# Five matmuls per weight tile instead of six: hi and lo of the activations side by side, three PSUM banks per unit

## The chip, the cores and the metric

The kernel runs on 1 core of one Trainium2 chip. The metric is the device time in microseconds (us) of one execution; for the kernel before it is the median of three runs. One profiled execution gives the trace that all rows below come from.

## The reference, cut to what matters

The program computes one inference step of a two-layer decoder trunk for 512 prompt tokens and 8 x 4 sample tokens, 544 token columns in all, with a model width of 1024. Nearly all of its work is matrix products in fp32. Layer 0 mixes a gated short convolution with sliding-window attention, layer 1 is a gated linear recurrence (HGRN2), and each is followed by a ConvFFN. Residuals and RMS norms stand around each part.

```python
def conv_ffn(xn, prev, w_up, conv_w, w_down):
    a, b = jnp.split(xn @ w_up, 2, axis=-1)
    a, new_prev = causal_dwconv(a, prev, conv_w)
    return (jax.nn.gelu(a) * b) @ w_down, new_prev

def run_trunk(...):
    for l in range(DEPTH):
        h = rms_norm(x, p['norm_mix_pre'][l])
        if l % 2 == 0:
            mix, c, kk, vv = mixer_ab(h, ..., p['w_in_ab'][j], ..., p['w_out_ab'][j])
        else:
            mix, S = mixer_c(h, hgrn_prev[j], p['w_in_c'][j], lbs[l], p['hgrn_norm_g'][j], p['w_out_c'][j])
        x = x + rms_norm(mix, p['norm_mix_post'][l])
        h = rms_norm(x, p['norm_ffn_pre'][l])
        fo, fs = conv_ffn(h, ffn_prev[l], p['w_ffn_up'][l], p['ffn_conv_w'][l], p['w_ffn_down'][l])
        x = x + rms_norm(fo, p['norm_ffn_post'][l])
```

D_FF is 2816, so w_up is 1024 x 5632 and w_down 2816 x 1024.

## The kernel before, in words

**Tiling.** Activations stand transposed: 128 features on the partitions, the 544 tokens along the free dimension. A weight tile is 128 x 128. A *unit* is one column block of a weight matrix, 8 weight tiles deep (11 in the down phases), and it gives one output tile of 128 features x 544 tokens. Two units of 11 add up to one output tile of a down phase. The phases run one after another: in_ab (18 units), out_ab (8), up0 (44), down0 (16), in_c (32), out_c (8), up1 (44), down1 (16).

**Three products for one.** An fp32 product is made of fp32r matmuls. Weights and activations are each split in a hi part (rounded to fp32r) and a lo part (what is left), and for each weight tile TensorE computes w_hi x hi, w_hi x lo and w_lo x hi. A PSUM bank holds 512 fp32 columns, so the 544 tokens are cut in two halves of 272: that is 3 x 2 = 6 matmuls of 272 columns per weight tile (`half`, L351 to L368), into the two banks of `acc[0]` (even units) or `acc[1]` (odd units).

**The engines.** SP loads the raw weights of unit n+4. ScalarE (ACT) rounds a half unit's weights to w_hi (`split`, L693), VectorE (DVE) subtracts to w_lo (`split`, L1036), and TensorE (PE) waits for `lo_ready`. The weights are split four half units ahead. There is no scheduler: each engine's queue is the order in which its function is written, and engines meet in semaphores. `half_done` counts the finished half units, `evac` the tiles taken out of PSUM; before unit u, PE waits until unit u-2 has been taken out.

**An up phase.** Two units make a *pair*: the even unit gives `a`, the odd unit gives `b` of one tile of g = gelu(conv(a)) * b. The `up` functions of ACT (L866) and DVE (L1267) go through four steps t = 0 to 3 for each pair, each of which starts with one `split`. Then, in the order of time for one pair:

- t = 1: DVE takes the even unit out of PSUM with the multiplication by rstd (L1281, into S[0]); ACT makes the first tap of the convolution (L880); POOL copies the sample columns (L1572 to L1576).
- t = 2: DVE adds the other taps (`conv`, L1053 to L1057); ACT computes gelu (L884); POOL multiplies it by rstd (L1631, `gate_ready`).
- t = 3: DVE takes the odd unit out with the multiplication by that gate (L1287, into S[3]); ACT rounds to g_hi (L890); DVE subtracts to g_lo (L1289).

The pairs run from 0 to 21; pairs 2 to 19 are in a hardware loop, pairs 0, 1, 20 and 21 are written out. Pair 0 is different: `first_pair` runs its two units interleaved while the normed tiles arrive, DVE copies both out (L1073), and `stats` (L401) multiplies the squares by ones for the norm.

**Out and down phases** take each output tile out with one copy (L1203). The last half unit of such a phase is computed by `last_half` (L375), one half of the tokens after the other.

## Time and profile before

| | us |
|---|---|
| median of 3 runs | 1489.02 (1487.93 to 1490.28) |
| the profiled execution's own time | 1488.02 |
| its span in the trace | 1486.2 |
| TensorE matmul busy | 1394.4 (94%) |
| VectorE busy | 867.9 (58%) |
| ScalarE busy | 557.0 (37%) |
| GpSimd busy | 318.5 (21%) |

The span runs from the first to the last instruction; the profiled execution's own time is 1.8 us longer, and the median of the runs 1.0 us above that. A busy TensorE says that matmuls are in its pipeline, not that it is at its peak: how long one really takes is the distance from its start to the next one's start. In a timeline row the first number is the start, the second how long the row's instructions took together (x2 is two of them), and the bracket at the end is the idle time of the engine before it and what ended that. Since a duration contains the pipeline's own depth, the next instruction of the same engine can start before the one ahead has ended.

### The profile page before, as it was taken

To read this page: it belongs to the slowest core of one execution; us is meant where nothing else is said; L and a number is where in the kernel's file an instruction comes from. 1 tells how busy PE (TensorE), PEld (TensorE's weight loads), DVE (VectorE), ACT (ScalarE), POOL (GpSimd) and SP (SyncE) were. 2 spreads that over 40 slices of the span, in tenths; PEclk is the share of its full clock that TensorE was granted. 3 is DMA by queue.
4 is the path that set the end of the run, shared out by engine and by line. 5 is a ranking of instruction groups with operands and counts; after the bars stand their busy time and mean duration, and the time that the engine had idled before them with its cause. 6 is when DMAs were issued, how large, how long until landed. Compare 5 with 4: busy or idle time off the path is not lost.

```text
span 1486.2 us, 27553 instructions
## 1 busy us (share of the span) xinstructions
PE 1394.4 (94%) x10588; PEld 1357.5 (91%) x10588; DVE 867.9 (58%) x1319; ACT 557.0 (37%) x1022; POOL 318.5 (21%) x405
## 2 busy tenths in 40 slices
PE   9899997999999999977999999989799999999995
PEld 8887896999999999967899898889699999999995
DVE  6356538665656522268877878864766566563224
ACT  5234334433333322235544444433443333332221
POOL 2123224111111100143222223221511111111002
PEclk9989998999999999989999999989899999999998
DMA  7311131222222322221222212112122222233211
GB/s 262 102 34 53 58 88 37 90 85 87 92 88 85 117 94 82 75 72 57 73 86 86 83 68 78 60 72 87 44 84 87 92 90 85 85 111 110 78 39 60
DMA packets 38526, 123.32 MB, mean 83 GB/s; under 512 B 4104, under 2 KB 9864, under 8 KB 38344
## 3 DMA queue, kind: packets, MB, share of 16 engines
q1 hardware_dynamic: 31888, 110.74, 23.0%
q10 hardware_dynamic: 6408, 11.38, 2.1%
q8 instruction: 38, 0.62, 0.2%
q0 software_dynamic: 176, 0.44, 0.1%
q14 instruction: 16, 0.13, 0.0%
HBM read 113.98 MB, written 8.57 MB: 82 GB/s over the span
## 4 chain that ended last, share of the span: by engine, by line
PE 76%; DVE 15%; issue 4%; ACT 3%; ACTq 1%; DMA 0%; DVEq 0%; POOL 0%; SPq 0%
PE acc L365 67%; DVE w_lo L1036 2%; PE aux L576 2%; DVE x L1237 2%; DVE mix L1232 1%; DVE lev L1334 1%; PE aux L613 1%; PE acc L383 1%; DVE v_s L1489 1%; DVE scratch L1440 1%; DVE h_lo L1044 1%; DVE lev L1328 1%; PE aux L487 1%; DVE c_E L1491 1%; PE aux L467 1%
## 5 line engine op out<-in xcount | busy, mean ns | idle before, releaser
L1036 DVE TENSOR_TENSOR w_lo<-raw,w_hi 128x512 fp32r<-128x512 f32 (+1 forms) x372 | 320.5, 864 | 401.3 <-ACT w_hi L693 400.4
L365 PE MATMUL acc<-h_hi,w_hi 128*128 128x272 f32 x2208 | 477.1, 298 | 35.8 <-DVE h_lo L1044 32.2
L365 PE MATMUL acc<-h_hi,w_lo 128*128 128x272 f32 x2208 | 464.8, 293 | 0.0
L365 PE MATMUL acc<-h_lo,w_hi 128*128 128x272 f32 x2208 | 463.9, 292 | 0.0
L365 PEld LDWEIGHTS acc<-h_hi,w_hi 128*128 128x128 f32 x2208 | 355.4, 193 | 46.8 <-issue 26.5
L693 ACT CAST w_hi<-raw 128x512 fp32r<-128x512 f32 (+1 forms) x372 | 238.4, 643 | 423.4 <-PE acc L365 410.1
L365 PEld LDWEIGHTS acc<-h_lo,w_hi 128*128 128x128 f32 x2208 | 355.9, 193 | 0.0
L365 PEld LDWEIGHTS acc<-h_hi,w_lo 128*128 128x128 f32 x2208 | 353.1, 193 | 0.0
L365 PE MATMUL acc<-g_hi,w_lo 128*128 128x272 f32 x684 | 141.6, 288 | 0.0
L365 PE MATMUL acc<-g_hi,w_hi 128*128 128x272 f32 x684 | 141.4, 288 | 0.0
L365 PE MATMUL acc<-g_lo,w_hi 128*128 128x272 f32 x684 | 141.0, 288 | 0.0
L365 PEld LDWEIGHTS acc<-g_hi,w_hi 128*128 128x128 f32 x684 | 107.6, 188 | 0.0
L365 PEld LDWEIGHTS acc<-g_lo,w_hi 128*128 128x128 f32 x684 | 107.5, 189 | 0.0
L365 PEld LDWEIGHTS acc<-g_hi,w_lo 128*128 128x128 f32 x684 | 106.7, 189 | 0.0
L1544 POOL TENSOR_TENSOR scratch<-scratch 128x544 f32<-128x544 f32 x40 | 60.0, 1499 | 211.6 <-ACT scratch L826 195.7
L1631 POOL TENSOR_TENSOR scratch<-scratch,rstd 128x544 f32<-128x544 f32 x44 | 60.0, 1363 | 169.1 <-ACT scratch L884 169.1
L884 ACT ACTIVATE scratch<-scratch 128x544 f32<-128x544 f32 x44 | 29.0, 659 | 112.2 <-DVE scratch L1057 112.2
L890 ACT CAST g_hi<-scratch 128x544 f32 (+1 forms) x44 | 28.5, 647 | 98.0 <-DVE scratch L1287 93.7
L1572 POOL COPY sp<-st_f 128x16 f32 (+1 forms) x44 | 8.8, 200 | 256.0 <-DVE scratch L1281 243.0
L880 ACT ACTIVATE scratch<-scratch,vec 128x544 f32<-128x544 f32 x44 | 33.0, 751 | 65.7 <-DVE scratch L1281 64.0
L1289 DVE TENSOR_TENSOR g_lo<-scratch,g_hi 128x544 f32 (+1 forms) x42 | 30.5, 726 | 38.3 <-ACT g_hi L890 38.3
L365 PE MATMUL acc<-y_hi,w_hi 128*128 128x272 f32 x240 | 51.1, 294 | 1.7 <-DVE y_lo L1445 1.6
(244 smaller groups left out, 1640.8 us busy)
## 6 DMA issues: line engine op xcount, KB each, us to landing
raw<-in_w_up SPq DMA_DIRECT2D x88, 512.0 KB, 3.4
raw<-in_w_down SPq DMA_DIRECT2D x32, 704.0 KB, 4.0
raw<-in_w_in_c SPq DMA_DIRECT2D x32, 512.0 KB, 3.5
raw<-in_w_in_ab SPq DMA_DIRECT2D x18, 512.0 KB, 3.8
raw<-in_w_out_ab SPq DMA_DIRECT2D x8, 512.0 KB, 3.5
S<-in_state ACTq DMA_DIRECT2D x8, 512.0 KB, 4.2
o_ss<-Snew ACTq DMA_DIRECT2D x8, 512.0 KB, 2.6
raw<-in_w_out_c SPq DMA_DIRECT2D x8, 512.0 KB, 3.5
```

The lines of the kernel that those rows point to most:

```text
L365: mm = pe.matmul(acc[out][:, t, 0:H], w[slot][:, cols], mv[:, kk_, t * H:(t + 1) * H], start=start and k == 0 and q == 0, stop=stop and k ...
L383: mm = pe.matmul(acc[1][:, t, 0:H], w[n % 2][:, cols], mv[:, kt_base + k, t * H:(t + 1) * H], start=False, stop=k == kts - 1 and q == 2)
L576: mm = pe.matmul(out, lhs[:, cs], moving, start=True, stop=True)
L693: act.copy(w_hi[n % 2][:, h_ * HALF:h_ * HALF + kts * P], raw[n % 4][:, cols]).then_inc(hi_ready, 1)
L880: act.activation(S[1][:], S[0][:], ACT.Copy, scale=vec[:, bass.ds(w + u + 2 * i, 1)]).then_inc(tap_ready, 1)
L884: act.activation(S[2][:], S[1][:], ACT.Gelu_apprx_tanh).then_inc(act_done, 1)
L890: act.copy(g_hi[:, u + 2 * i, :], S[3][:]).then_inc(g_hi_ready, 1)
L1036: dve.tensor_tensor(w_lo[n % 2][:, to], raw[n % 4][:, cols], w_hi[n % 2][:, to], ALU.subtract).then_inc(lo_ready, 1)
L1237: dve.scalar_tensor_tensor(x[:, k, :], mix[:, k, :], col(pg, k), x[:, k, :], ALU.mult, ALU.add).then_inc(x_new, 1)
L1289: dve.tensor_tensor(g_lo[:, j, :], S[3][:], g_hi[:, j, :], ALU.subtract).then_inc(g_ready, 1)
L1544: pool.tensor_tensor(S[2][:], S[2][:], S[e][:], ALU.add).then_inc(sq_added, 1)
L1631: pool.tensor_tensor(S[2][:], S[2][:], rstd[:], ALU.mult).then_inc(gate_ready, 1)
```

## The change

In out_ab, up0, down0, out_c, up1 and down1 the six matmuls per weight tile become five. The hi and lo of an activation tile stand side by side in one row of 1088 columns (`h_pair`, `y_pair`, `g_pair`). w_hi is multiplied with this row in three matmuls of 364, 364 and 360 columns, each into its own PSUM bank; w_lo is multiplied with hi in two matmuls of 272, added to the first bank and to the last 272 columns of the third. A unit then holds three banks instead of two (the third is `aux0` or `aux1`), and its result is the sum of two 544-column strips: the one begins at the start of the first bank, the other 180 columns into the second. ACT copies the second strip to SBUF (`cross_out`), and DVE adds the first to it (`wide_out`).

What follows from this:

- In the up phases the rescaling by rstd and the multiplication by the gate are no longer part of the evacuation: they are instructions of their own behind it, and what waited for `evac` (ACT's tap and g_hi, POOL's copies) now waits for `rescaled`.
- `stats` uses aux2 and aux3 instead of aux0 and aux1.
- in_ab, in_c, the first two tiles of out_c and the last tile of each out and down phase keep six matmuls.
- Smaller scratch space for DMA descriptors, and another order of two overlaid buffers.

```diff
+            def wide_half(m, off, out, pair, kt_base, start, stop, tile_waits=None, ks=None, signal=1):
...
+                b0, b1, b2 = wide[out]
...
+                    both = pair[:, kk_, :, :].rearrange("p a t -> p (a t)")
+                    first, last = start and k == 0, stop and k == kts - 1
+                    for i, (b, c) in enumerate(((b0, W0), (b1, W0), (b2, W1))):
+                        pe.matmul(b[:, 0:c], w_hi[slot][:, cols], both[:, i * W0:i * W0 + c], start=first,
+                                  stop=last and i == 1, skip_group_check=True)
+                    for t, b in enumerate((b0[:, 0:H], b2[:, W1 - H:W1])):
+                        mm = pe.matmul(b, w_lo[slot][:, cols], both[:, t * H:(t + 1) * H], start=False, stop=last,
+                                       skip_group_check=True)
...
+            def cross_out(done, i):
+
+                act.wait_ge(half_done, done)
+                act.copy(cross[i][:, 0:T - W1], wide[i][1][:, T - W0:W0])
+                act.copy(cross[i][:, T - W1:T], wide[i][2][:, 0:W1]).then_inc(cross_ready, 1)
...
+            def wide_out(out, i, count):
+
+                dve.wait_ge(cross_ready, count)
+                dve.tensor_tensor(out[:, 0:W0], wide[i][0][:, 0:W0], cross[i][:, 0:W0], ALU.add)
+                return dve.tensor_tensor(out[:, W0:T], wide[i][1][:, 0:T - W0], cross[i][:, W0:T], ALU.add
+                                         ).then_inc(evac, 1)
...
-                            if t == 1 and u == 0 and first:
+                            if first and u == 0 and t == 1:
+                                for z in range(2):
+                                    cross_out(2 * (UNIT0[name] + z) + 2, z)
                                 norm_root(2 + 4 * layer, rstd)
+                            elif t % 2 and not (first and u == 0):
+                                cross_out(2 * UNIT0[name] + 4 * u + t + 1 + 8 * i, t // 2)
...
                             if t == 1:
-                                dve.wait_ge(half_done, 2 * UNIT0[name] + 4 * u + 2 + 8 * i)
                                 dve.wait_ge(sp_ready, pair)
-                                dve.tensor_tensor(tok2(S[0][:]), acc_v[0], tok2(rstd[:]), ALU.mult).then_inc(evac, 1)
+                                wide_out(S[0], 0, crossed(name, 2 * u) + 4 * i)
+                                dve.wait_ge(evac, tile(name, 2 * u) + 4 * i)
+                                dve.tensor_tensor(S[0][:], S[0][:], rstd[:], ALU.mult).then_inc(rescaled, 1)
                             if t == 2:
+                                dve.wait_ge(rescaled, RESCALED[name] + 2 * u + 1 + 4 * i)
                                 conv(S[0], col(w, j), col(w + KF, j), pair, pair)
                             if t == 3:
-                                dve.wait_ge(half_done, 2 * UNIT0[name] + 4 * u + 4 + 8 * i)
+                                wide_out(S[3], 1, crossed(name, 2 * u + 1) + 4 * i)
                                 dve.wait_ge(gate_ready, pair + CA + 1)
-                                dve.tensor_tensor(tok2(S[3][:]), acc_v[1], tok2(S[2][:]), ALU.mult).then_inc(evac, 1)
+                                dve.wait_ge(evac, tile(name, 2 * u + 1) + 4 * i)
+                                dve.tensor_tensor(S[3][:], S[3][:], S[2][:], ALU.mult).then_inc(rescaled, 1)
+                                dve.wait_ge(rescaled, RESCALED[name] + 2 * u + 2 + 4 * i)
                                 dve.wait_ge(g_hi_ready, pair + 1)
                                 dve.tensor_tensor(g_lo[:, j, :], S[3][:], g_hi[:, j, :], ALU.subtract
                                                   ).then_inc(g_ready, 1)
```

The two places that matter below are the queues of DVE and ACT in one pair of an up phase. DVE's queue in pair 1 of up0 before the change, from the two splits of t = 0 and t = 1 on:

```order
207 L1036 TENSOR_TENSOR w_lo<-raw,w_hi 128x512 [waits hi_ready] x2
208 L1281 TENSOR_TENSOR scratch<-acc,rstd 128x544 [waits sp_ready,half_done]
209 L1036 TENSOR_TENSOR w_lo<-raw,w_hi 128x512 [waits hi_ready]
210 L1053 SCALAR_TENSOR_TENSOR scratch<-scratch,vec 128x511 [waits sp_ready,tap_ready]
211 L1054 SCALAR_TENSOR_TENSOR scratch<-sp,vec,scratch 128x32
212 L1056 SCALAR_TENSOR_TENSOR scratch<-scratch,vec 128x510 [waits dve_step]
213 L1057 SCALAR_TENSOR_TENSOR scratch<-sp,vec,scratch 128x32
214 L1036 TENSOR_TENSOR w_lo<-raw,w_hi 128x512 [waits hi_ready]
215 L1287 TENSOR_TENSOR scratch<-acc,scratch 128x544 [waits gate_ready,half_done]
216 L1289 TENSOR_TENSOR g_lo<-scratch,g_hi 128x544 [waits g_hi_ready]
```

The same stretch after it, up to the multiplication by the gate:

```order
217 L1127 TENSOR_TENSOR scratch<-acc,cross 128x364 [waits cross_ready,sp_ready]
218 L1128 TENSOR_TENSOR scratch<-acc,cross 128x180
219 L1351 TENSOR_TENSOR scratch<-scratch,rstd 128x544 [waits evac]
220 L1092 TENSOR_TENSOR w_lo<-raw,w_hi 128x512 [waits hi_ready]
221 L1109 SCALAR_TENSOR_TENSOR scratch<-scratch,vec 128x511 [waits sp_ready,tap_ready,rescaled]
222 L1110 SCALAR_TENSOR_TENSOR scratch<-sp,vec,scratch 128x32
223 L1112 SCALAR_TENSOR_TENSOR scratch<-scratch,vec 128x510 [waits dve_step]
224 L1113 SCALAR_TENSOR_TENSOR scratch<-sp,vec,scratch 128x32
225 L1092 TENSOR_TENSOR w_lo<-raw,w_hi 128x512 [waits hi_ready]
226 L1127 TENSOR_TENSOR scratch<-acc,cross 128x364 [waits cross_ready]
227 L1128 TENSOR_TENSOR scratch<-acc,cross 128x180
228 L1359 TENSOR_TENSOR scratch<-scratch 128x544 [waits evac,gate_ready]
```

Where one instruction took a unit out of PSUM, three stand in a row: two additions and the multiplication.

ACT's queue of the same pair before, from its first split to g_hi:

```order
189 L693 CAST w_hi<-raw 128x512 [waits half_done,raw_ready2]
190 L693 CAST w_hi<-raw 128x512 [waits half_done]
191 L880 ACTIVATE scratch<-scratch,vec 128x544 [waits evac]
192 L693 CAST w_hi<-raw 128x512 [waits half_done,raw_ready3]
193 L884 ACTIVATE scratch<-scratch 128x544 [waits conv_done]
194 L693 CAST w_hi<-raw 128x512 [waits half_done]
195 L890 CAST g_hi<-scratch 128x544 [waits evac]
```

And after:

```order
207 L741 CAST w_hi<-raw 128x512 [waits half_done,raw_ready2]
208 L741 CAST w_hi<-raw 128x512 [waits half_done]
209 L760 COPY cross<-acc 128x184 [waits half_done]
210 L761 COPY cross<-aux 128x360
211 L937 ACTIVATE scratch<-scratch,vec 128x544 [waits rescaled]
212 L741 CAST w_hi<-raw 128x512 [waits half_done,raw_ready3]
213 L941 ACTIVATE scratch<-scratch 128x544 [waits conv_done]
214 L741 CAST w_hi<-raw 128x512 [waits half_done]
215 L760 COPY cross<-acc 128x184 [waits half_done]
216 L761 COPY cross<-aux 128x360
217 L944 CAST g_pair<-scratch 128x544 [waits rescaled]
```

Two pairs of copies have come in, each behind a split; nothing has left.

## Rows read from the trace of the kernel before

**Rows 1.** The page: TensorE's share, and the chain that ended last.

```profile
PE 1394.4 (94%) x10588; PEld 1357.5 (91%) x10588; DVE 867.9 (58%) x1319; ACT 557.0 (37%) x1022; POOL 318.5 (21%) x405
...
PE 76%; DVE 15%; issue 4%; ACT 3%; ACTq 1%; DMA 0%; DVEq 0%; POOL 0%; SPq 0%
```

**Rows 2.** Windows: start:end, length, busy us of the five engines, PEclk, DMA, GB/s.

```profile
300.00:400.00 100.00, 100.00 (x801) 100.00 (x800) 59.96 (x92) 36.45 (x59) 16.68 (x43) 1.00 0.28 89
```

**Rows 3.** Timeline of PE in up0, from 500 us on; twelve rows of x2 lie between.

```profile
499.93 0.41 PE L365 MATMUL acc<-h_hi,w_hi 128*128 128x272 f32 x2
...
502.94 0.29 PE L365 MATMUL acc<-h_hi,w_hi 128*128 128x272 f32 x1
```

**Rows 4.** Timeline of PE in in_c: fp32r matmuls of 512 columns, then fp32 ones.

```profile
797.30 0.63 PE L601 MATMUL aux<-vbd,kt_s 96*128 96x512 f32 x2
797.77 0.61 PE L607 MATMUL aux<-AT,vt 128*128 128x128 f32 x4
...
799.76 1.95 PE L613 MATMUL aux<-c_qG,S 128*128 128x4 f32 x16
```

**Rows 5.** Timeline of PE at the start, granted clock at half.

```profile
11.13 0.66 PE L365 MATMUL acc<-h_hi,w_hi 128*128 128x272 f32 x2
...
12.04 0.66 PE L365 MATMUL acc<-h_hi,w_lo 128*128 128x272 f32 x2
```

**Rows 6.** Timeline of DVE in up0: pair 0's copies, pair 1's end, all of pair 2.

```profile
255.31 1.38 DVE L1073 COPY scratch<-acc 128x544 f32<-128x544 f32 x2 [0.61 <-PE acc L365]
...
275.75 0.71 DVE L1287 TENSOR_TENSOR scratch<-acc,scratch 128x544 f32<-128x544 f32 x1
...
280.31 0.72 DVE L1281 TENSOR_TENSOR scratch<-acc,rstd 128x544 f32<-128x544 f32 x1
...
283.74 0.25 DVE L1054 SCALAR_TENSOR_TENSOR scratch<-sp,vec,scratch 128x32 f32<-128x32 f32 x1
284.13 0.75 DVE L1056 SCALAR_TENSOR_TENSOR scratch<-scratch,vec 128x510 f32<-128x510 f32 x1
...
286.28 1.45 DVE L1036 TENSOR_TENSOR w_lo<-raw,w_hi 128x512 fp32r<-128x512 f32 x1 [1.23 <-ACT w_hi L693]
287.65 0.71 DVE L1287 TENSOR_TENSOR scratch<-acc,scratch 128x544 f32<-128x544 f32 x1
289.30 0.72 DVE L1289 TENSOR_TENSOR g_lo<-scratch,g_hi 128x544 f32 x1 [0.93 <-ACT g_hi L890]
289.94 1.29 DVE L1036 TENSOR_TENSOR w_lo<-raw,w_hi 128x512 fp32r<-128x512 f32 x2
291.14 0.72 DVE L1281 TENSOR_TENSOR scratch<-acc,rstd 128x544 f32<-128x544 f32 x1
```

**Rows 7.** Timeline of ACT over the same pair.

```profile
281.18 0.75 ACT L880 ACTIVATE scratch<-scratch,vec 128x544 f32<-128x544 f32 x1 [1.59 <-DVE scratch L1281]
...
288.49 0.65 ACT L890 CAST g_hi<-scratch 128x544 f32 x1 [2.25 <-DVE scratch L1287]
289.05 1.14 ACT L693 CAST w_hi<-raw 128x512 fp32r<-128x512 f32 x2
```

**Rows 8.** Timeline of DVE in up0's steady state, 400 to 425 us.

```profile
410.44 0.72 DVE L1281 TENSOR_TENSOR scratch<-acc,rstd 128x544 f32<-128x544 f32 x1
...
421.86 0.69 DVE L1036 TENSOR_TENSOR w_lo<-raw,w_hi 128x512 fp32r<-128x512 f32 x1 [0.85 <-ACT w_hi L693]
422.47 0.72 DVE L1281 TENSOR_TENSOR scratch<-acc,rstd 128x544 f32<-128x544 f32 x1
```

**Rows 9.** Groups by form: DVE from PSUM and SBUF, ACT from PSUM; busy us, mean ns.

```profile
L1120 DVE TENSOR_TENSOR pr<-aux,bias 128x512 f32<-128x512 f32 x12 | 7.7, 682 | 0.7 <-PE aux L467 0.6
L1120 DVE TENSOR_TENSOR pr<-aux,bias 128x256 f32<-128x256 f32 x4 | 1.5, 417 | 0.8 <-PE aux L467 0.8
L992 ACT COPY vt<-aux 128x512 f32<-128x512 f32 x8 | 4.5, 566 | 0.0
```

**Rows 10.** Timeline of PE in up0: the start of pair 2's odd unit.

```profile
276.59 0.51 PE L365 MATMUL acc<-h_hi,w_hi 128*128 128x272 f32 x2 [0.79 <-DVE scratch L1287]
```

More of the change, by code:

```diff
@@ L68 @@
 UNITS = _n
-RESCALED = {"in_ab": 0, "up0": 2, "in_c": 4, "up1": 6}
+WIDE = (("out_ab", KD - 1), ("up0", 2 * KF), ("down0", KD - 1), ("out_c", KD - 3), ("up1", 2 * KF), ("down1", KD - 1))
+CROSS0 = {name: sum(c for _, c in WIDE[:i]) for i, (name, _) in enumerate(WIDE)}
+W0, W1 = 364, 360
+FIRST_WIDE = {"out_c": 2}
+RESCALED = {"in_ab": 0, "up0": 2, "in_c": 2 + 2 * KF, "up1": 4 + 2 * KF}
 V_GAIN = 0
@@ L168, in build @@
         tail_a = sb("tail_a", [P, CA, 2])
+        cross = [sb(f"cross{i}", [P, T]) for i in range(2)]
         raw = [sb(f"raw{i}", [P, KFH * P]) for i in range(4)]
@@ L223, in build @@
             with ExitStack() as a:
-                g_hi = sb("g_hi", [P, KF, T], F32R, a)
-                g_lo = sb("g_lo", [P, KF, T], F32R, a)
+                g_pair = sb("g_pair", [P, KF, 2, T], F32R, a)
+                g_hi, g_lo = g_pair[:, :, 0, :], g_pair[:, :, 1, :]
         acc = [ctx.enter_context(nc.psum_tensor(f"acc{i}", [P, 2, 512], F32)) for i in range(2)]
         A = [bank(f"aux{i}") for i in range(4)]
+        wide = [(acc[i][:, 0, :], acc[i][:, 1, :], A[i]) for i in range(2)]
         raw_ready = [sem(f"raw_ready{i}") for i in range(4)]
@@ L508, in _, with out_phase @@
                         f()
-            def out_phase(name, moving, norm, ready, first=0):
+            def out_phase(name, norm, ready, first=0):
                 for tile in range(first, KD):
@@ L516, in out_phase @@
                         if tile == KD - 1 and e == 1:
-                            last_half(m, moving, 4)
-                            continue
-                        half(m, 0, tile % 2, moving, 4 * e, e == 0, e == 1, ready if tile == 0 else None)
+                            last_half(m, (y_hi, y_lo), 4)
+                        elif tile == KD - 1:
+                            half(m, 0, tile % 2, (y_hi, y_lo), 0, True, False)
+                        else:
+                            wide_half(m, 0, tile % 2, y_pair, 4 * e, e == 0, e == 1, ready if tile == 0 else None)
                 stats(norm)
@@ L672, in _ @@
                      ks=[3], signal=1 + u)
-            out_phase("out_c", (y_hi, y_lo), 5, None, first=2)
+            out_phase("out_c", 5, None, first=2)
             ffn(1)
@@ L885, in up @@
                             if t == 3:
-                                if first and u == 0:
-                                    act.wait_ge(rescaled, RESCALED[name] + 2)
-                                else:
-                                    act.wait_ge(evac, tile(name, 2 * u + 1) + 4 * i)
+                                act.wait_ge(rescaled, RESCALED[name] + 2 * u + 2 + 4 * i)
                                 act.copy(g_hi[:, u + 2 * i, :], S[3][:]).then_inc(g_hi_ready, 1)
@@ L1071, in first_pair @@
                 for u, out in enumerate(outs):
-                    dve.wait_ge(half_done, m + 2 * u + 2)
-                    dve.tensor_copy(tok2(out), acc_v[u]).then_inc(evac, 1)
+                    if name in CROSS0:
+                        wide_out(out, u, crossed(name, u))
+                    else:
+                        dve.wait_ge(half_done, m + 2 * u + 2)
+                        dve.tensor_copy(tok2(out), acc_v[u]).then_inc(evac, 1)
                 for q in halves_at(1, True):
@@ L1198, in _, with out_tile @@
                     dve.tensor_tensor(y_lo[:, GRP + c, :], S[0][:], y_hi[:, GRP + c, :], ALU.subtract).then_inc(g_ready, 1)
-            def out_tile(u_done, out, k):
-                dve.wait_ge(half_done, u_done)
-                dve.tensor_copy(tok2(mix[:, k, :]), acc_v[out]).then_inc(evac, 1)
+            def out_tile(count, out, k):
+                wide_out(mix[:, k, :], out, count)
             def last_out(u_done, post):
@@ L1635, in ffn @@
                     step.n = base + 3 * j
-                    gate(j, evac, tile(f"up{layer}", 0) + 2 * j)
+                    gate(j, rescaled, RESCALED[f"up{layer}"] + 1 + 2 * j)
                 step.n = base + 3 * KF
```

73 lines of the change are left out of this document (50 added, 23 removed).

## The prediction

> **What bounds the kernel now.** I read the page first: TensorE is busy for 94% of the span and makes up 76% of the chain that ended last, so what it does per weight tile is the first candidate [rows 1]. The windows show the up and down phases filled: between 300 and 400 us its 800 matmuls leave no idle time, at full granted clock (2.4 GHz), while DVE is busy for 60% and ACT for 36% [rows 2]. The timeline gives the rate: from 499.93 to 502.94 us stand 24 matmuls of 272 columns, 125.4 ns each, so a weight tile takes 6 x 125.4 = 752 ns and a pair of units (16 weight tiles) 12.03 us [rows 3]. DVE in the steady state shows the same period, 422.47 - 410.44 = 12.03 us, and waits in each: 0.85 us before the split of t = 1 [rows 8].
>
> Idle time in a period doesn't say how much work still fits in it. An up phase has a second loop, which runs through DVE and ACT alone: evacuate the even unit, tap, split, conv, gelu, split, gate, evacuate the odd unit, g_hi, g_lo, two splits, and the next even unit. How long it takes when TensorE does not hold it up can be read once, in up0's pair 2. It starts late, after an activation table load, and its last two splits run back to back without waiting: from L1281 to the next L1281 it takes 291.14 - 280.31 = 10.83 us [rows 6]. So the loop has 12.03 - 10.83 = 1.20 us of room per pair. That is the number against which the change's additions stand. In pair 1 it was already the one that bound: TensorE waited 0.79 us there for L1287 [rows 10].
>
> **TensorE: what a removed instruction is worth.** Before and after, a weight tile streams 1632 columns: 6 x 272, and 364 + 364 + 360 + 272 + 272. Only a cost per instruction can be saved. At 2.4 GHz 272 columns are 113.3 ns, and a matmul takes 125.4, so 12.1 ns are more than one column per cycle. Whether these 12.1 ns belong to the instruction or to its columns shows at another length. The two fp32r matmuls of 512 columns take 797.77 - 797.30 = 0.47 us, 235 ns each, where 512/2.4 = 213 [rows 4]: 22 ns more, not 12. A line through both gives 0.457 ns per column and 1.2 ns per instruction. At half clock, four matmuls take 0.91 us [rows 5], 227.5 ns each against 272/1.2 = 226.7, so no cost per instruction appears there either. A weight load isn't what bounds: with 4 moving columns 16 matmuls take 1.95 us, at most 122 ns each with their loads [rows 4]. I take 1.2 ns, between 0 and 12.1.
>
> The Trainium skill ("TensorE: Matmul & The Clock Gate", section "Wait — 56ns, not 53.3ns?") gives a fixed cost of about 2.5 ns per warm matmul. By it the 1108 removed instructions would save 2.8 us in all. It disagrees with the 125.4 ns above, which its N/2.4 + 2.5 would put at 115.8, but it speaks, as the 512-column rows do, against a large saving per instruction.
>
> The change reaches 7 x 8 weight tiles in out_ab, 5 x 8 in out_c, 7 x 22 in each down phase and 44 x 8 in each up phase: 404 outside the up phases and 704 in them, 1108 in all. Outside: 404 x 1.2 ns = 0.5 us saved (bounds 0 and 404 x 12.1 ns = 4.9 us). In the up phases the saving counts only if TensorE still bounds them.
>
> **DVE and ACT: what a pair gains in length.** At t = 1, L1281 (0.72 us) becomes two additions and a multiplication. For an operation that reads PSUM and SBUF, 512 columns take 682 ns and 256 take 417 [rows 9]: 1.035 ns per column and 152 ns besides. So 364 columns are 0.53 us and 180 are 0.34. Back to back the second starts about 0.09 us before the first ends (two splits of 0.69 take 1.29 [rows 6, 8]): 0.44 + 0.34 = 0.78 us. The multiplication waits for the additions by a semaphore of DVE's own; the same kind of wait stands between L1054 (283.74 + 0.25) and L1056 (284.13), 0.14 us [rows 6]. It is 128x544 like L1281, 0.72 us. ACT's tap started 0.87 us after L1281 [rows 7] and now waits for the multiplication: 0.78 + 0.14 = 0.92 us later. At t = 3, L1287 (0.71 us) is replaced in the same way: g_hi comes 0.92 us later. Both stand on the loop, since conv needs the tap and the next even unit stands behind g_lo in DVE's queue. Sum: 1.84 us.
>
> ACT's copies of 184 and 360 columns lie beside that. 512 columns from PSUM take 0.57 us [rows 9], so both together take about 0.7. At t = 1, ACT has g_hi and two splits before them (288.49 to 289.05 + 1.14 = 290.19 [rows 7]); the copies would be ready at 290.9, and DVE comes to the next even unit at 291.14 [rows 6]. At t = 3 DVE's split, 1.45 us long beside POOL's work, covers them [rows 6]. So I cost them at nothing on the loop, with only 0.2 us to spare at t = 1; without that cover each 0.1 us costs 3.8 us in all. The queue behind them is ACT's: tap and g_hi, which wait for DVE anyway.
>
> The loop then takes 10.83 + 1.84 = 12.67 us, 0.64 more than TensorE's 12.03. TensorE falls behind through `evac`: it may not start an odd unit before the odd unit of the previous pair is out.
>
> **The sum for one layer.** Unit 5 starts when pair 1's odd unit is out, unit 43 when pair 20's is: 19 turns.
> - 19 x 0.64 = 12.2 us.
> - Start: for pair 0 DVE copied two units in 1.38 us, waiting on nothing but TensorE [rows 6]; now the first strip's copy (0.7) and 2 x 0.78 come before DVE's next split, +0.9. Pair 1 adds 0.92 before its evacuation of the odd unit and 0.78 instead of 0.71 in it. Unit 5 starts 1.9 us later.
> - The turn from pair 1 to pair 2 has the table load: 287.65 - 275.75 = 11.90 us [rows 6], 1.07 over 10.83. It was hidden in TensorE's 12.03 and no longer is: +1.1.
> - End: the last g_lo comes later still, while TensorE has 11 weight tiles of the down phase (8.3 us) to do before it needs it. My estimate is 0.5 us uncovered.
>
> Together 15.7 us, for both layers 31.4; less 0.5 us outside. In out and down phases the longer evacuation is covered: a tile lasts 8 or 22 weight tiles (6.0 or 16.5 us), and it has no loop of this kind. 1488.0 (the profiled execution) + 31.4 - 0.5 = 1518.9 us; the median of the runs was 1.0 us above that execution, so 1520 us.
>
> **Bounds of the unknown.** The additions may cost as little as 0.70 us per evacuation, if the semaphore wait vanishes and they pipeline better: a turn of 12.23 us, 3.8 + 1.9 + 1.1 + 0.3 = 7.1 us per layer, and with TensorE's 4.9 us at its upper bound 1497. Or as much as 1.2 us (a wait of 0.14 at each of three semaphores, and both additions at full length): 13.23 us, 22.8 + 2.5 + 1.1 + 1.0 = 27.4 per layer, 1543.
>
> **The rivals.**
> - *The new work fits in the idle time and each instruction has its 12.1 ns.* The place is the up phase, where DVE is idle for 40% [rows 2]. It decides if an evacuation gains less than 0.60 us, half of the room. Then all 1108 instructions count: 1108 x 12.1 ns = 13.4 us, less 2 x 0.8 at pair 0: 1477 us, faster. For it: the 12.1 ns are there at 272 columns. Against it: 235 ns at 512, and that DVE's idle time is spent waiting for ACT inside the loop, where the additions can't be moved.
> - *The change does nothing.* The additions fit, but the columns cost what they cost: 1108 x 1.2 ns = 1.3 us against 1.6 at pair 0: 1489 us. For it the 512-column rows, against it the loop's length.
> - *The loop grows by more.* ACT's copies are not covered at t = 1, and every new wait in the hardware loop costs its 0.14 us: 0.5 us more per turn, x 38 = 19, so 1539 us. For it: the margin of 0.2 us. Against: most waits are long fulfilled when their instruction comes up.
>
> **How the numbers follow.** Forecast 0.81, own range 1501 to 1535; both savings 0.06; nothing 0.05; more 0.08. A measurement of this kernel can tell 0.2% (3 us) from no change. Faster: 0.06 and a bit of the second, 0.07. Same: 0.05. Slower: 0.88. The range 1500 to 1539 leaves out the first two rivals and the tails of the others.
>
> **What would show it.** In the profile after: DVE's turn in the up phases at 12.5 to 12.9 us and no longer a split that waits for TensorE; TensorE idle about 0.6 us once per pair, released by the second addition; ACT's g_hi about 1.7 us after the additions begin; wide matmuls of 364 columns 167 ns apart, and down phases within 1% of their old length. I am wrong if TensorE stays without gaps in the up phases (the loop was counted too long), or if a weight tile in the down phases takes under 745 ns (a cost per instruction after all).

## The result, and the profile after

| us | before | changed |
|---|---|---|
| median of the runs | 1489.65 (1487.93 to 1490.46, 4 runs) | 1519.97 (1517.67 to 1520.41, 4 runs) |
| the profiled execution's own time | 1488.02 | 1519.75 |
| its span | 1486.2 | 1518.0 |

Ratio 1.0204, 95% interval 1.0189 to 1.0218: the change costs 30 us. 1520 was forecast.

The page of the changed kernel, with the chain that ended last:

```profile
PE 1406.3 (93%) x9480; PEld 1360.5 (90%) x9480; DVE 932.3 (61%) x1517; ACT 613.7 (40%) x1250; POOL 318.5 (21%) x405
...
PE 42%; DVE 26%; issue 19%; ACT 6%; POOL 5%; ACTq 1%; DVEq 1%; POOLq 0%; DMA 0%; SPq 0%
```

TensorE's busy share fell only from 94 to 93%, but its share of the chain fell from 76 to 42% and DVE's rose from 15 to 26% [rows 1]. The window of 300 to 400 us, where no idle time was before [rows 2]; columns are busy us (and instructions) of PE, PEld, DVE, ACT and POOL, then granted clock, DMA share and GB/s:

```profile
300.00:400.00 100.00, 97.10 (x636) 95.41 (x635) 68.48 (x119) 42.04 (x88) 16.23 (x40) 1.00 0.27 84
```

DVE's timeline from the two additions of the even unit in one pair to those of the even unit in the next (start, duration, and in brackets the idle time before and what ended it):

```profile
408.91 0.53 DVE L1127 TENSOR_TENSOR scratch<-acc,cross 128x364 f32<-128x364 f32 x1
409.36 0.34 DVE L1128 TENSOR_TENSOR scratch<-acc,cross 128x180 f32<-128x180 f32 x1
409.72 0.73 DVE L1351 TENSOR_TENSOR scratch<-scratch,rstd 128x544 f32<-128x544 f32 x1
411.90 0.69 DVE L1092 TENSOR_TENSOR w_lo<-raw,w_hi 128x512 fp32r<-128x512 f32 x1 [1.45 <-ACT w_hi L741]
...
415.71 1.45 DVE L1092 TENSOR_TENSOR w_lo<-raw,w_hi 128x512 fp32r<-128x512 f32 x1 [1.24 <-ACT w_hi L741]
417.08 0.52 DVE L1127 TENSOR_TENSOR scratch<-acc,cross 128x364 f32<-128x364 f32 x1
417.53 0.33 DVE L1128 TENSOR_TENSOR scratch<-acc,cross 128x180 f32<-128x180 f32 x1
417.89 0.72 DVE L1359 TENSOR_TENSOR scratch<-scratch 128x544 f32<-128x544 f32 x1
419.64 0.73 DVE L1362 TENSOR_TENSOR g_pair<-scratch,g_pair 128x544 f32 x1 [1.02 <-ACT g_pair L944]
420.28 1.29 DVE L1092 TENSOR_TENSOR w_lo<-raw,w_hi 128x512 fp32r<-128x512 f32 x2
421.48 0.53 DVE L1127 TENSOR_TENSOR scratch<-acc,cross 128x364 f32<-128x364 f32 x1
```

One turn is 421.48 - 408.91 = 12.57 us. The turns alternate between 12.57 and 12.66, 12.61 in the mean, against 12.03 before [rows 8]. The split of t = 1 no longer waits for TensorE, as it did there: the two splits run back to back (1.29 us), like those of the free turn [rows 6]. ACT's timeline over the same stretch:

```profile
418.74 0.65 ACT L944 CAST g_pair<-scratch 128x544 f32 x1 [2.50 <-DVE scratch L1359]
419.29 1.14 ACT L741 CAST w_hi<-raw 128x512 fp32r<-128x512 f32 x2
420.33 0.30 ACT L760 COPY cross<-acc 128x184 f32<-128x184 f32 x1
420.54 0.46 ACT L761 COPY cross<-aux 128x360 f32<-128x360 f32 x1
```

The copies are ready at 421.00, and DVE comes for them at 421.48. TensorE's timeline shows who waits for whom, and where (before the odd unit of pair 2, before that of pair 3, before one in the steady state, and in the down phase before the last g_lo):

```profile
278.17 0.60 PE L400 MATMUL acc<-h_pair,w_hi 128*128 128x364 f32 x2 [1.65 <-DVE scratch L1128]
...
291.80 0.59 PE L400 MATMUL acc<-h_pair,w_hi 128*128 128x364 f32 x2 [1.36 <-DVE scratch L1128]
...
417.17 0.29 PE L403 MATMUL acc<-h_pair,w_lo 128*128 128x272 f32 x1
417.30 0.28 PE L403 MATMUL aux<-h_pair,w_lo 128*128 128x272 f32 x1
417.99 0.59 PE L400 MATMUL acc<-h_pair,w_hi 128*128 128x364 f32 x2 [0.41 <-DVE scratch L1128]
418.42 0.32 PE L400 MATMUL aux<-h_pair,w_hi 128*128 128x360 f32 x1
...
534.18 0.60 PE L400 MATMUL acc<-g_pair,w_hi 128*128 128x364 f32 x2 [0.97 <-DVE g_pair L1362]
```

The distance 417.99 - 417.30 = 0.69 us, less the usual 0.13, is 0.56 us lost in this pair; in the pair before it the distance is 0.60, and 0.47 are lost. The two wide matmuls behind the stall then take 418.42 - 417.99 = 0.43 us, 0.10 more than the 0.33 of such a pair of matmuls elsewhere. So the pairs lose 0.66 and 0.57 us by turns, and 12.00 us of matmuls become 12.66 and 12.57. In the up phase each stall ends with the second addition of an odd unit, as forecast. The rate between the stalls:

```profile
400.35 0.49 PE L400 MATMUL acc<-h_pair,w_hi 128*128 128x364 f32 x2
400.69 0.33 PE L400 MATMUL aux<-h_pair,w_hi 128*128 128x360 f32 x1
400.85 0.29 PE L403 MATMUL acc<-h_pair,w_lo 128*128 128x272 f32 x1
400.97 0.29 PE L403 MATMUL aux<-h_pair,w_lo 128*128 128x272 f32 x1
401.10 0.49 PE L400 MATMUL acc<-h_pair,w_hi 128*128 128x364 f32 x2
```

From w_hi to w_hi 0.75 us: five matmuls take what six took.

### The profile page after: what moved, and what is told of

It is laid out like the page before. It is cut to its first block, busy times and chain, and to the rows that moved or that the text cites. A ratio compares the mean times of both kernels' runs of the same rounds, so it can differ in the third digit from the quotient of the medians.

```text
span 1518.0 us, 26005 instructions
## 1 busy us (share of the span) xinstructions
PE 1406.3 (93%) x9480; PEld 1360.5 (90%) x9480; DVE 932.3 (61%) x1517; ACT 613.7 (40%) x1250; POOL 318.5 (21%) x405
## 4 chain that ended last, share of the span: by engine, by line
PE 42%; DVE 26%; issue 19%; ACT 6%; POOL 5%; ACTq 1%; DVEq 1%; POOLq 0%; DMA 0%; SPq 0%
PE acc L380 14%; PE acc L400 9%; PE aux L400 4%; DVE w_lo L1092 4%; PE aux L403 3%; POOL scratch L1704 3%; PE acc L403 3%; DVE scratch L1127 3%; DVE scratch L1351 2%; DVE scratch L1359 2%; PE aux L624 2%; DVE x L1306 2%; ACT g_pair L944 2%; DVE scratch L1128 2%; ACT w_hi L741 1%
## 5 line engine op out<-in xcount | busy, mean ns | idle before, releaser
L400 PE MATMUL acc<-h_pair,w_hi 128*128 128x364 f32 x1408 | 357.7, 336 | 40.9 <-DVE h_pair L1100 21.5
L380 PE MATMUL acc<-h_pair,w_hi 128*128 128x272 f32 x1600 | 288.0, 304 | 13.0 <-DVE h_pair L1100 11.1
L400 PEld LDWEIGHTS acc<-h_pair,w_hi 128*128 128x128 f32 x1408 | 224.5, 191 | 53.0 <-issue 36.2
L380 PEld LDWEIGHTS acc<-h_pair,w_hi 128*128 128x128 f32 x1600 | 238.4, 198 | 20.3 <-issue 10.8
L400 PE MATMUL aux<-h_pair,w_hi 128*128 128x360 f32 x704 | 233.1, 331 | 0.0
L403 PE MATMUL aux<-h_pair,w_lo 128*128 128x272 f32 x704 | 205.6, 292 | 0.0
L403 PE MATMUL acc<-h_pair,w_lo 128*128 128x272 f32 x704 | 203.6, 289 | 0.0
L380 PE MATMUL acc<-h_pair,w_lo 128*128 128x272 f32 x800 | 171.7, 297 | 0.0
L400 PE MATMUL acc<-g_pair,w_hi 128*128 128x364 f32 x616 | 152.5, 329 | 1.9 <-DVE g_pair L1362 1.9
L403 PEld LDWEIGHTS acc<-h_pair,w_lo 128*128 128x128 f32 x704 | 135.2, 192 | 0.0
L400 PEld LDWEIGHTS aux<-h_pair,w_hi 128*128 128x128 f32 x704 | 134.2, 191 | 0.0
L403 PEld LDWEIGHTS aux<-h_pair,w_lo 128*128 128x128 f32 x704 | 133.8, 190 | 0.0
L380 PEld LDWEIGHTS acc<-h_pair,w_lo 128*128 128x128 f32 x800 | 131.4, 197 | 0.0
```

Of the source, the lines that this page charges most:

```text
L380: mm = pe.matmul(acc[out][:, t, 0:H], w[slot][:, cols], mv[:, kk_, t * H:(t + 1) * H], start=start and k == 0 and q == 0, stop=stop and k ...
L400: pe.matmul(b[:, 0:c], w_hi[slot][:, cols], both[:, i * W0:i * W0 + c], start=first, stop=last and i == 1, skip_group_check=True)
L403: mm = pe.matmul(b, w_lo[slot][:, cols], both[:, t * H:(t + 1) * H], start=False, stop=last, skip_group_check=True)
```

## The experiments

Every ratio is taken against executions of the kernel before that were made beside those of the run; their medians lie between 1488.44 and 1489.88 us, so a ratio says more than the difference of two medians of the table. Beside the medians I use one length from each trace: an up phase with its down phase, from the first matmul of the statistics ahead of up to the first of those behind down. It is the same in both layers to 0.1 us, and free of what happens elsewhere. Its ends in layer 0, before and changed:

```profile
255.77 1.99 PE L409 MATMUL aux<-scratch,ones 128*128 128x272 f32 x8
...
643.52 1.31 PE L409 MATMUL aux<-scratch,ones 128*128 128x272 f32 x5
```

```profile
255.71 1.99 PE L451 MATMUL aux<-scratch,ones 128*128 128x272 f32 x8
...
658.11 1.08 PE L451 MATMUL aux<-scratch,ones 128*128 128x272 f32 x4
```

| kernel | median us | ratio to before (95%) | up + down us | turn us |
|---|---|---|---|---|
| before | 1489.6 | 1 | 387.75 | 12.03 |
| changed | 1519.97 | 1.0204 (1.0189 to 1.0218) | 402.40 | 12.61 |
| e1 five only in out and down | 1490.66 | 1.0008 (0.9999 to 1.0017) | 388.05 | 12.05 |
| e2 five, old evacuation | 1487.23 | 0.9986 (0.9977 to 0.9995) | 386.98 | 12.00 |
| e3 six, new evacuation | 1519.27 | 1.0203 (1.0188 to 1.0219) | 402.70 | 12.61 |
| e4 reordered | 1487.37 | 0.9987 (0.9978 to 0.9996) | 387.22 | 11.79 |
| e5 four matmuls | 1516.83 | 1.0189 (1.0174 to 1.0205) | 401.94 | 12.59 |
| e6 ACT's copies twice | 1524.96 | 1.0245 (1.0229 to 1.0261) | 405.06 | 12.70 |
| e7 a third addition | 1537.65 | 1.0329 (1.0313 to 1.0345) | 411.64 | 13.05 |
| e8 half the dose on six | 1491.24 | 1.0014 (1.0005 to 1.0023) | 388.88 | 12.03 |
| e9 reordered, first pair plain | 1486.79 | 0.9985 (0.9976 to 0.9994) | 386.51 | 11.79 |
| e10 copies first only | 1517.47 | 1.0188 (1.0171 to 1.0205) | 402.35 | 12.61 |
| e11 additions first only | 1503.63 | 1.0096 (1.0079 to 1.0113) | 395.63 | 12.30 |

The turn is the mean distance in the steady state between DVE's multiplications by the gate.

**Which half of the change costs.** e1, the five matmuls kept in out and down phases only:

```diff
-WIDE = (("out_ab", KD - 1), ("up0", 2 * KF), ("down0", KD - 1), ("out_c", KD - 3), ("up1", 2 * KF), ("down1", KD - 1))
+WIDE = (("out_ab", KD - 1), ("down0", KD - 1), ("out_c", KD - 3), ("down1", KD - 1))
...
```

The up phases get their old evacuation back with it.

> Five matmuls per weight tile only in the out and down phases (404 weight tiles); the up phases and their evacuation as before. Loop theory: no loop through VectorE and ScalarE exists there, so nothing is added, and TensorE saves 404 x about 2 ns = 0.8 us: 1488 to 1490 us, the same as before. Rival, a fixed 12.1 ns per matmul instruction: 404 x 12.1 ns = 4.9 us less, 1484.8 us. Rival, wide matmuls into three banks or the longer evacuation cost time by themselves: slower here too, 1492 us or more.

The loss is gone, and nothing is gained: 1490.66 us lies 0.7 above what I expected, and the layer is 0.30 us longer than before although 154 matmul instructions per layer are gone. The reason is in the up phases, whose looped pairs differ in e1 from those before only in where the operands lie: hi and lo side by side. There six matmuls take 12.05 us per pair instead of 12.03.

e2, five matmuls everywhere, but DVE takes a unit out of its first two banks with one instruction as before (the second strip isn't added, so part of the product is left out):

```diff
-                                wide_out(S[3], 1, crossed(name, 2 * u + 1) + 4 * i)
+                                dve.wait_ge(half_done, 2 * UNIT0[name] + 4 * u + 4 + 8 * i)
...
-                                dve.tensor_tensor(S[3][:], S[3][:], S[2][:], ALU.mult).then_inc(rescaled, 1)
+                                dve.tensor_tensor(tok2(S[3][:]), acc_v[1], tok2(S[2][:]), ALU.mult).then_inc(evac, 1)
```

> Five matmuls in all phases of the change, but each tile is taken out of PSUM as before, by one instruction; the columns that lie elsewhere are not added, so the sum of the strips is left out. ScalarE and VectorE do what they did before. Loop theory: the whole loss is gone and TensorE's saving is left, 1108 x 1 to 2.5 ns = 1 to 3 us: 1487 to 1488.5 us. Rival, 12.1 ns per instruction: 1476 us. Rival, the wide matmuls are the loss: about 1520 us.

e3, the reverse: the six old matmuls, with the copies and additions of the changed kernel (part of what is copied and added is read from a bank that holds nothing of the unit, so the sums are not those of the program):

```diff
             def wide_half(m, off, out, pair, kt_base, start, stop, tile_waits=None, ks=None, signal=1):
...
+                half(m, off, out, (pair[:, :, 0, :], pair[:, :, 1, :]), kt_base, start, stop, tile_waits, ks, signal)
```

> Six matmuls of 272 columns everywhere as before, but the evacuation of the changed kernel: two ScalarE copies of 184 and 360 columns, two VectorE additions of 364 and 180, the multiplication behind them. The slices read stand elsewhere in PSUM, so the values summed are not the reference's. Loop theory: as slow as the changed kernel, a turn of VectorE of 12.6 us in the up phases, 1519 to 1522 us. Rival, the loss is on TensorE's side (three banks, wide matmuls): 1490 to 1500 us.

The whole cost is in e3 and none in e2 or e1. With the old evacuation, five matmuls bring 387.75 - 386.98 = 0.77 us per layer for 352 + 154 fewer instructions (1.5 ns each), and a turn that TensorE sets of 12.00 instead of 12.03 us (1.7 ns for each of 16). Over the whole kernel it is 2.4 us, 2.2 ns each; by the interval of the ratio it is 0.7 to 3.4 us, so the traces tell it better. Over 92 weight tiles of down0 a tile takes 751.7 ns before, 750.0 ns in the changed kernel, and 753.3 ns in e3, which has six matmuls on the side-by-side operands. So what a removed instruction brings is 1.7 ns against the kernel before, and 3.3 ns with the operands in the same place: the new place of the operands took back half of it.

**Whether TensorE has any part in the new time.** e5 leaves out, in every weight tile of the up phases, the product of w_lo with the first 272 tokens (704 matmuls, 88 us; the expectation words the place and the count wrongly):

```diff
                     for t, b in enumerate((b0[:, 0:H], b2[:, W1 - H:W1])):
+                        if pair is h_pair and t == 0:
+                            continue
```

> The changed kernel with four matmuls instead of five per weight tile in the up phases (one of the two 272-column matmuls on w_lo, the one of the pair's first unit, is left out, so one part of the product is missing). That is 752 matmuls fewer, 126 ns each, 95 us of TensorE's work. Theory A (the loop of evacuations on VectorE and ScalarE sets the up phases): nothing follows, 1517 to 1521 us, the turn of VectorE's loop stays 12.6 us, and TensorE idles some 2 us more in each pair. Theory B (TensorE still sets them, and the added time is in its own matmuls): about 1520 - 88 = 1432 us, turn near 10.8 us.

88 us of matmuls less moved the median by 3 us (0.2 below what theory A allowed) and a layer by 0.46 us. TensorE's rows before two odd units then read

```profile
405.30 0.60 PE L400 MATMUL acc<-h_pair,w_hi 128*128 128x364 f32 x2 [0.98 <-DVE scratch L1130]
...
417.94 0.42 PE L400 MATMUL acc<-h_pair,w_hi 128*128 128x364 f32 x1 [2.40 <-DVE scratch L1130]
```

2.40 us of waiting where the changed kernel shows 0.41: the pair lost 16 matmuls of 0.125 us, 2.0 us, and TensorE waits them away. In about a third of the pairs the wait is only 0.8 to 1.0 us, like the one at 405.30: ahead of it the granted clock was at its lower level for some of the pair's matmuls, and these took the rest of the wait. The turn stays at 12.59 us in all of them.

**DVE's additions or ACT's copies.** e6 makes the copies twice in the up phases:

```diff
+            def cross_out(done, i, times=1):
...
+                for _ in range(times - 1):
+                    act.copy(keep[:, 0:T - W1], wide[i][1][:, T - W0:W0])
+                    act.copy(keep[:, T - W1:T], wide[i][2][:, 0:W1])
...
+                                cross_out(2 * UNIT0[name] + 4 * u + t + 1 + 8 * i, t // 2, 2)
```

> The changed kernel with each of ScalarE's copies out of the third bank made twice in the up phases (the second pair of copies goes to a buffer that nothing reads): 0.56 us more for ScalarE per unit. Theory A (VectorE's chain sets the turn, the copies have 0.5 us to spare at the first unit and 0.8 at the second): 1519 to 1524 us, turn 12.6 to 12.75. Theory C (ScalarE's added copies are what lengthened the turn): 0.56 to 1.12 us more per pair, 38 pairs, 1541 to 1562 us.

ACT and DVE in e6:

```profile
410.63 0.48 ACT L764 COPY cross<-aux 128x360 f32<-128x360 f32 x1
```

```profile
409.90 1.29 DVE L1095 TENSOR_TENSOR w_lo<-raw,w_hi 128x512 fp32r<-128x512 f32 x2
411.15 0.54 DVE L1130 TENSOR_TENSOR scratch<-acc,cross 128x364 f32<-128x364 f32 x1
```

The last copy ends at 411.11 and the addition starts at 411.15, 1.25 us behind the start of the two splits, where the changed kernel has 421.48 - 420.28 = 1.20: the 0.5 us to spare are used up, and a little more. The turn grew by 0.09 us. Beside 19 x 0.09 us the turn with the table load brought 0.45 us per layer (14.01 against 13.56), and the turn before it 0.41, which puts the median 1 us above what theory A allowed. ACT had 84 x 0.57 = 48 us more to do (busy for 661.9 us instead of 613.7), and it cost 5.

e7 puts a third addition on DVE at t = 3:

```diff
+            def wide_out(out, i, count, times=1):
...
+                for _ in range(times - 1):
+                    dve.tensor_tensor(keep[:, 0:W0], wide[i][0][:, 0:W0], cross[i][:, 0:W0], ALU.add)
...
+                                wide_out(S[3], 1, crossed(name, 2 * u + 1) + 4 * i, 2)
```

> The changed kernel with one more addition of 364 columns on VectorE in each pair of the up phases, at the second unit, out of a bank into a buffer that nothing reads (0.53 us). Theory A (VectorE's instructions are the loop and there is no room left in it): the turn goes from 12.6 to 13.15 us, 38 turns: 1520 + 20 = 1540 us (1536 to 1544). Rival (part of the turn is waiting for another engine, and the addition falls into it): under 1530 us.

```profile
421.63 0.52 DVE L1128 TENSOR_TENSOR keep<-acc,cross 128x364 f32<-128x364 f32 x1
422.08 0.52 DVE L1129 TENSOR_TENSOR scratch<-acc,cross 128x364 f32<-128x364 f32 x1
422.52 0.33 DVE L1130 TENSOR_TENSOR scratch<-acc,cross 128x180 f32<-128x180 f32 x1
```

The turn grew by 0.44 us, the distance between two starts (0.45), not the duration of 0.52 that I had counted: the next instruction starts before the last has ended. A layer became 9.24 us longer, 21 x 0.44: DVE's loop has no room left.

**Whether it is a threshold.** e8 adds to the kernel before one multiplication of 544 columns per pair at t = 3:

```diff
+                                dve.tensor_tensor(tok2(keep[:]), acc_v[1], tok2(S[2][:]), ALU.mult)
                                 dve.tensor_tensor(tok2(S[3][:]), acc_v[1], tok2(S[2][:]), ALU.mult).then_inc(evac, 1)
```

> The kernel before (six matmuls, plain copies) with one more instruction on VectorE in each pair of the up phases, at the second unit: a multiplication of 544 columns out of a bank into a buffer that nothing reads, 0.65 to 0.7 us, where the turn of VectorE's loop had 1.20 us of room. Theory A (a threshold: only what goes over the room counts): the 17 plain turns of each phase hide it, the first turns and the table turn show some 1.1 us per layer, 1489.6 + 2 = 1491 to 1493 us, turn 12.03 us. Rival (each microsecond on VectorE counts, in proportion): 0.68 x 38 = 26 us, 1515 us.

0.64 us on DVE in each of 42 pairs (27 us, the growth of DVE's busy time) cost 1.13 us per layer, and 1.4 us in the median (2 us by the ratio). The 1.13 us are lost in the first turns, where the loop and not TensorE sets the time; behind them the turn stays TensorE's 12.03. In the steady state the split of t = 1 waits less, and that is all:

```profile
407.41 0.71 DVE L1287 TENSOR_TENSOR keep<-acc,scratch 128x544 f32<-128x544 f32 x1
408.05 0.71 DVE L1288 TENSOR_TENSOR scratch<-acc,scratch 128x544 f32<-128x544 f32 x1
...
410.33 0.69 DVE L1036 TENSOR_TENSOR w_lo<-raw,w_hi 128x512 fp32r<-128x512 f32 x1
411.25 0.69 DVE L1036 TENSOR_TENSOR w_lo<-raw,w_hi 128x512 fp32r<-128x512 f32 x1 [0.23 <-ACT w_hi L693]
```

0.23 us of waiting where there were 0.85 [rows 8]. So the change's 1.79 us cost 0.59 only because 1.20 were free.

**A version that hides the additions.** In the changed kernel's timeline DVE waits 1.24 us before the split of t = 3, for ACT's gelu and the split behind it, and then makes the additions. The odd unit has left TensorE by then. e4 moves the additions into that wait, and ACT's copies ahead of gelu:

```diff
-                            elif t % 2 and not (first and u == 0):
-                                cross_out(2 * UNIT0[name] + 4 * u + t + 1 + 8 * i, t // 2)
+                            elif t in (1, 2) and not (first and u == 0):
+                                cross_out(2 * UNIT0[name] + 4 * u + 2 * t + 8 * i, t - 1)
...
+                            if t == 3:
+                                wide_out(S[3], 1, crossed(name, 2 * u + 1) + 4 * i)
                             for q in halves_at(t, first and u == 0):
                                 split(2 * UNIT0[name] + 4 * u + q + s_off, 8 * i if s_off == 0 else 0)
...
                             if t == 3:
-                                wide_out(S[3], 1, crossed(name, 2 * u + 1) + 4 * i)
                                 dve.wait_ge(gate_ready, pair + CA + 1)
```

> The changed kernel, with one thing reordered: ScalarE copies the odd unit's strip ahead of gelu, and VectorE adds the odd unit's strips ahead of its last split, where it stands idle for 1.23 us waiting for ScalarE. All results as in the changed kernel. Loop theory: the turn loses 0.92 of 12.62 us and falls to 11.7, under TensorE's 12.0, so the up phases are bound by TensorE again: 1488 to 1493 us. Rival, the loop is longer by what ScalarE has to do (its copies now delay gelu by their 0.6 us and by the wait for the odd unit): a turn of 12.2 to 12.4 us, 1500 to 1508 us. Rival, VectorE's sum of work counts and not its place: unchanged at 1520 us.

DVE and POOL in e4:

```profile
416.98 0.53 DVE L1127 TENSOR_TENSOR scratch<-acc,cross 128x364 f32<-128x364 f32 x1
...
418.30 1.45 DVE L1092 TENSOR_TENSOR w_lo<-raw,w_hi 128x512 fp32r<-128x512 f32 x1 [0.54 <-ACT w_hi L741]
419.67 0.71 DVE L1360 TENSOR_TENSOR scratch<-scratch 128x544 f32<-128x544 f32 x1
```

```profile
417.84 1.36 POOL L1705 TENSOR_TENSOR scratch<-scratch,rstd 128x544 f32<-128x544 f32 x1 [3.70 <-ACT scratch L941]
```

The same instructions, with 0.54 us of the wait left over. DVE's turn is 11.79 us (I expected 11.7), below the 12.00 of five matmuls, so DVE catches up with TensorE turn by turn; behind the stall after the statistics TensorE has one gap in up0 (0.25 us, at 282.84) and then none. 32 us come back, the 30 of the loss and the 2 that e2 shows with no additions at all. e4 is faster than before by 0.13% (0.04 to 0.22); its median lies 0.6 us below the range that I had given.

e10 and e11 are its two halves. e10 has the edit on ACT alone, e11 the one on DVE alone.

> Half of the reordered kernel: ScalarE copies the second unit's third bank ahead of gelu, VectorE's order as in the changed kernel (split, then additions). Theory A (the loop's added time is VectorE's additions behind the last split, at the head of the product with the gate): nothing is gained, turn 12.6 us, 1517 to 1521 us. Rival (the copies on ScalarE set the turn, and taking them out of the way behind gelu's split is what helped): turn near 11.8 us, 1488 us.

> The other half: VectorE's two additions of the second unit stand ahead of the last split, ScalarE's copies stay behind gelu and its split. The additions can then start only when the second copy has ended, 1.2 us after gelu's end, and the split waits behind them. Theory A (the additions are free only inside VectorE's wait for gelu and the split behind it, for which the copies must be done before it): most of the gain is missed; the turn is 12.4 us if the split then runs at 0.69 us, 13.2 us if it still takes 1.45 us: 1513 to 1542 us. Rival (the place of the additions on VectorE is all that counts): turn near 11.8 us, 1488 us.

e10 gains nothing in the turn (12.61 us). e11 gains 0.32 us per turn, more than I had allowed at its better end, and not by filling the wait, since its additions begin when ACT's copies end. The wait is even longer:

```profile
412.15 0.54 DVE L1127 TENSOR_TENSOR scratch<-acc,cross 128x364 f32<-128x364 f32 x1 [1.80 <-ACT cross L761]
412.61 0.33 DVE L1128 TENSOR_TENSOR scratch<-acc,cross 128x180 f32<-128x180 f32 x1
412.86 0.68 DVE L1092 TENSOR_TENSOR w_lo<-raw,w_hi 128x512 fp32r<-128x512 f32 x1
```

```profile
411.12 1.37 POOL L1705 TENSOR_TENSOR scratch<-scratch,rstd 128x544 f32<-128x544 f32 x1 [3.71 <-ACT scratch L941]
```

The split now starts at 412.86, after POOL's multiplication has ended (411.12 + 1.37 = 412.49), and takes 0.68 us instead of 1.45, 0.77 less. The longer wait takes back 1.80 - 1.24 = 0.56 of it, and 0.11 are gained behind the second addition, which the split follows by 0.25 us and the gate's multiplication followed by 0.36: 0.77 - 0.56 + 0.11 = 0.32. Only both edits together take the additions off the loop.

e9 is e4 with the first pair of each up phase as before, six matmuls and plain copies:

```diff
-WIDE = (("out_ab", KD - 1), ("up0", 2 * KF), ("down0", KD - 1), ("out_c", KD - 3), ("up1", 2 * KF), ("down1", KD - 1))
+WIDE = (("out_ab", KD - 1), ("up0", 2 * KF - 2), ("down0", KD - 1), ("out_c", KD - 3), ("up1", 2 * KF - 2), ("down1", KD - 1))
...
```

> The reordered kernel (ScalarE's copies of the second unit ahead of gelu, VectorE's additions ahead of the last split), with the first pair of each up phase as before: six matmuls and plain copies out of two banks. Theory A: the stall of TensorE of 0.8 us after the statistics of each of the two up phases goes, 1487.4 - 1.6 = 1485.8 us (1484.5 to 1487). Rival (the first pair's evacuation is late behind the statistics, whatever its form): 1487.4 us, no change.

The trace gives 387.22 - 386.51 = 0.71 us per layer back, the stall of 0.8 us behind the statistics less what the 16 more instructions of the first pair cost. The medians (0.9985 and 0.9987 of before) can't tell the two apart.

## Why the prediction was right, step by step

- *The loop that bounds.* Right. The turn read in one pair that TensorE didn't hold up, 10.83 us, and the 1.20 us of room hold in the runs: e8 stays inside it, the change and e3 go over it by 0.6, e7 by 1.0. (The 24 matmuls of [rows 3] are the first row's two and eleven rows of x2 behind it, not twelve between; the 125.4 ns hold.)
- *The size of the loop's growth.* Right in the sum, less so in its parts. An evacuation took 0.83 us more at t = 1 (the tap starts 1.70 us behind the first addition, and started 0.87 behind L1281) and 0.82 at t = 3 (g_hi 1.66 behind the first addition, where it was 0.84), not 0.92: the multiplication starts 0.02 to 0.03 us after the second addition has ended, so the semaphore wait of 0.14 that I took from the conv isn't there. What I hadn't counted made up for it: g_lo starts 0.90 or 0.98 us after g_hi, by turns, where it was 0.81 or 0.82. 0.83 + 0.82 + 0.13 = 1.78 and a turn of 10.83 + 1.78 = 12.61, measured 12.61, forecast 12.67.
- *The per-layer terms.* 15.7 us were forecast and 402.40 - 387.75 = 14.65 measured (14.61 in layer 1). The turns: 19 x 0.59 = 11.2 (12.2). Unit 5 starts at 278.17, was 276.59 [rows 10]: 1.6 (1.9). The turn with the table load grew from 11.91 to 13.56 us, 1.06 more than the plain turns did (1.1). The stall before the down phase's last g_lo: 1.1 (0.5). These are 15.0 us, less 154 x 1.7 ns = 0.3 us that TensorE saves in the down phase.
- *TensorE's saving per instruction.* Taken as 1.2 ns of 0 to 12.1; measured 1.5 to 2.2, which over 1108 instructions is a difference of 1 us at most. A weight tile of the down phases takes 750.0 ns, above the 745 that would have meant a large cost per instruction. The 2.8 us that the Trainium skill's 2.5 ns would give in all ("TensorE: Matmul & The Clock Gate", section "Wait — 56ns, not 53.3ns?") stand beside the 2.4 us of e2. Its small cost per instruction agrees with the trace; its time per column doesn't: 364 columns lie 165 to 168 ns apart, where 364/2.4 + 2.5 is 154.
- *ACT's copies at no cost.* Right: e6 and e10. There were 0.5 us to spare, not 0.2, since the copies of 184 and 360 columns follow each other by 0.21 us and are shorter than I had scaled them. The rival's 0.14 us for every new wait isn't there either: 0.02 to 0.03.
- *The closeness is partly luck.* The two layers brought 29.3 us where 31.4 were forecast. Another 2.6 us came from in_c and out_c, which the change doesn't slow. The two windows between the statistics, of before and of the changed kernel:

```profile
673.33:1079.78 406.45, 364.42 (x2722) 350.44 (x2721) 304.92 (x498) 183.81 (x378) 116.22 (x88) 0.95 0.22 73
```

```profile
687.90:1096.93 409.03, 367.24 (x2667) 353.20 (x2665) 304.81 (x502) 186.62 (x388) 116.35 (x88) 0.94 0.22 72
```

  TensorE ran more of its work at the lower clock level there (0.94 granted on the mean, 0.95 before). The same stretch of e4, with the same instructions in it, took 406.31 us at 0.95, so it isn't the change's doing; nor is it in e8, which has the instructions of the kernel before there and took 408.78. Over the thirteen traces this stretch lies between 405.89 (e7) and 409.03 us. So the profiled execution of the changed kernel has the longest stretch of all there, which no edit explains, and the difference of the medians, 30.3 us, is 1.4 below that of the two profiled ones.

What stays open: why g_lo waits 0.12 us longer for g_hi in the changed kernel (0.94 us from start to start in the mean of two turns, 0.82 before). The traces part it in two. With the new layout and the old evacuation (e1 and e2) it is 0.87, so 0.05 to 0.06 go with hi and lo side by side in `g_pair`. The other 0.07 show only with the new evacuation (the changed kernel, e3 and e4), and also in the pairs that are written out: 0.75 there, where before, e1 and e2 have 0.68. What is new in front of g_lo there is DVE's wait for `rescaled`. Neither was tried by itself.

## What to carry to other kernels

Before work is put on an engine that is half idle, look for the loop that this engine closes with others, and read its length in a turn that nothing holds up (a late start, a table load). What fits into that room costs nothing in the turns that the other engine sets (e8: 1.1 us per layer of the 13.4 that were added, all of it in the first turns), and what goes over it costs its full start-to-start distance in every turn (e7). If it goes over, an order that puts the new work inside a wait of the loop can be worth all of it: here 32 us with the same instructions, and only with the edits on both engines together. The edit on ACT alone brought nothing in the turn, the one on DVE alone 16 us, and those because a split got out of POOL's way.
